# Mixer stages: order of the branch products, their banks, the operand splits and the inverse steps

## The edit

Five things are done in each mixer. (1) The delta branch's four tiles and the output projection share a plan in which the branch tiles use the four banks that are no acc bank, the filler matmuls before the delta branch and before the output projection are dropped, and each branch tile is announced when its own half unit is used, where both tiles of a unit were announced at its end. (2) The transposes of the delta output move from behind the fourth tile of the HGRN2 branch to ahead of it. (3) ACT and DVE split both transposed outputs straight from the PSUM tile. (4) In the level steps, DVE's inverse step goes ahead of the gather of a level, and the start of the inverse goes ahead of the first half gate of level 2 where it went ahead of the second. (5) One small copy on ACT moves ahead of a logarithm.

```diff
@@ Plan
+    def halves(self, name, j, half):
+        if j + half == 0:
+            self.unit[name] = self.units
+        if half == 0:
+            self.units += 1
+        self.tile[name, 2 * j + half] = self.tiles
+        self.ready.append(("unit_used" if half else "half_used", self.units))
+        self.open()
@@ Plan.stages
-            self.from_units(("branch_hg", l), 2, per=2)
+            self.halves(("branch_hg", l), 0, 0)
+            self.halves(("branch_hg", l), 0, 1)
+            self.halves(("branch_hg", l), 1, 0)
             self.from_chip(("dn_T", l), 2)
-            self.from_units(("branch_dn", l), 2, per=2)
+            self.halves(("branch_hg", l), 1, 1)
+            self.banks(FOUR)
+            self.halves(("branch_dn", l), 0, 0)
...
             self.operand(("out", 4 + l))
-            self.banks(FOUR)
             self.out_units(4 + l, 0, 1, 2, 3)
@@ PE, mixer2
-                branch("branch_hg", 0)
+                branch("branch_hg", 0, 0, 0)
+                branch("branch_hg", 0, 0, 1)
+                branch("branch_hg", 0, 1, 0)
                 pe.wait_ge(sems["dn_out"], l + 1)
                 for j in range(2):
                     turn4(T[("dn_T", l)] + j, lambda b: dn_o[:, b % 2, hd(2 * j + b // 2)])
-                keep_warm(open_tile(T[("branch_dn", l)]), 2)
-                branch("branch_dn", 2)
-                out_proj(4 + l)
+                branch("branch_hg", 0, 1, 1)
+                for j in range(2):
+                    for half in range(2):
+                        branch("branch_dn", 2, j, half)
+                for j in range(4):
+                    out_unit(4 + l, j)
@@ PE, no longer called
-            def out_proj(n):
-                await_drained(("out", n))
-                keep_warm(acc[0], 2)
-                for j in range(4):
-                    out_unit(n, j)
@@ ACT
-            def take_turned_rows(t, dst, gain_col):
+            def split_turned_rows(t, q, gain_col):
                 act.wait_ge(*ready(t))
-                A(dst, bank[plan.bank[t]][:, :], ACT.Identity, scale=gain_col).then_inc(tile_taken[plan.bank[t]], 1)
+                A(pair(xT_hi, q), bank[plan.bank[t]][:, :], ACT.Identity, scale=gain_col).then_inc(sems["x_hi"], 1)
...
+                take(T[("ba", l)], baT[0:16, :], lambda ps: ps[0:16, 0:S])
                 A(soft, e, ACT.Ln, bias=1.0).then_inc(sems["hg_num"], 1)
                 act.wait_ge(sems["hg_num"], l + 1)
-                take(T[("ba", l)], baT[0:16, :], lambda ps: ps[0:16, 0:S])
...
                 for j in range(2):
-                    take_turned_rows(T[("dn_T", l)] + j, pair(oT_dn, j), head_gain(l, 0))
-                for j in range(2):
-                    act.wait_ge(*taken(T[("dn_T", l)] + j))
-                    split_pair(("branch", l), 2 + j, pair(oT_dn, j))
+                    split_turned_rows(T[("dn_T", l)] + j, 2 + j, head_gain(l, 0))
@@ DVE
+            def split_turned_rows(l, name, q0, gain_col):
+                for j in range(2):
+                    dve.wait_ge(sems["x_hi"], 4 * plan.sets[("branch", l)] + q0 + j + 1)
+                    V.scalar_tensor_tensor(pair(xT_lo, q0 + j), bank[plan.bank[plan.tile[(name, l)] + j]][:, :], gain_col,
+                                           pair(xT_hi, q0 + j).bitcast(F32), ALU.mult, ALU.subtract).then_inc(sems["x_lo"], 1)
+                dve.wait_ge(sems["x_lo"], 4 * plan.sets[("branch", l)] + q0 + 2)
+                for j in range(2):
+                    dve.sem_inc(tile_taken[plan.bank[plan.tile[(name, l)] + j]], 1)
@@ DVE, levels
                 for k in range(LEVELS + 2):
+                    if k in NEAR_AFTER_LEVEL:
+                        near_step(next(rows))
                     if 0 < k <= LEVELS:
                         gather(l, k)
-                    if k in NEAR_AFTER_LEVEL:
-                        near_step(next(rows))
                     prepare(k)
                     for g, half in GATE_AT[k]:
-                        if half == 1 and k == 2:
+                        if half == 0 and k == 2:
                             near_start()
@@ DVE, after the HGRN2 tiles are merged
                     if j == 1:
                         feed(U[("branch_hg", l)])
+                    if j == 2:
+                        split_turned_rows(l, "dn_T", 2, head_gain(l, 0))
                 feed(U[("branch_hg", l)] + 1, halves=(0,))
-                for q in range(2, 4):
-                    split_pair(("branch", l), q, pair(oT_dn, q - 2))
                 feed(U[("branch_hg", l)] + 1, halves=(1,))
```

More of the change, by code:

```diff
@@ L125, in open, with from_units @@
         self.tiles += 1
-    def from_units(self, name, n, per=1):
+    def from_units(self, name, n):
         self.unit[name] = self.units
@@ L131, in from_units @@
             self.units += 1
-            for _ in range(per):
-                self.ready.append(("unit_used", self.units))
-                self.open()
+            self.ready.append(("unit_used", self.units))
+            self.open()
[6 more added lines that the diff above has]
+        self.ready.append(("unit_used" if half else "half_used", self.units))
+        self.open()
     def operand(self, name):
@@ L332, in stages @@
             self.operand(("branch", l))
-            self.from_units(("branch_hg", l), 2, per=2)
+            self.halves(("branch_hg", l), 0, 0)
+            self.halves(("branch_hg", l), 0, 1)
+            self.halves(("branch_hg", l), 1, 0)
             self.from_chip(("dn_T", l), 2)
-            self.from_units(("branch_dn", l), 2, per=2)
+            self.halves(("branch_hg", l), 1, 1)
+            self.banks(FOUR)
+            self.halves(("branch_dn", l), 0, 0)
+            self.halves(("branch_dn", l), 0, 1)
+            self.halves(("branch_dn", l), 1, 0)
+            self.halves(("branch_dn", l), 1, 1)
             self.operand(("out", 4 + l))
-            self.banks(FOUR)
             self.out_units(4 + l, 0, 1, 2, 3)
@@ L684, in build @@
         mtmp = region(6144, KT, S)
-        oT_hg = region(0, 4, S)
-        oT_dn = region(1024, 4, S)
         conv = region(18432, 4, S)
@@ L1528, in mixer2 @@
                     i.then_inc(sems["tile_ready"], 1)
-                def branch(name, q0):
-                    for j in range(2):
[L1532 to L1547, removed]
@@ L1550, in mixer2, with branch @@
-                branch("branch_hg", 0)
+                def branch(name, q0, j, half):
+                    high = open_high(U[(name, l)] + j, half, 4)
+                    low = None
+                    ps = open_tile(T[(name, l), 2 * j + half])
+                    for f in range(2):
+                        dst, cs = ps[:, f * S:(f + 1) * S], slice(f * P, (f + 1) * P)
+                        for k in range(4):
+                            if j + half + f == 0 and k % 2 == 0:
+                                await_x(("branch", l), q0 + k // 2)
+                            for d in range(2):
+                                mm(dst, high[:, k, cs], x2[d][:, 2 * q0 + k, :], start=(k + d == 0), stop=False)
+                        if low is None:
+                            low = open_low(U[(name, l)] + j, half, 4)
+                        for k in range(4):
+                            i = mm(dst, low[:, k, cs], x2[0][:, 2 * q0 + k, :], start=False, stop=(k == 3))
+                    i.then_inc(sems["unit_used" if half else "half_used"], 1)
@@ L2113, in mixer2 @@
                         for j in range(2):
[L2114 to L2117, removed]
+                            split_turned_rows(T[("hg_T", l)] + j, j, head_gain(l, 1))
                     if v == LEVELS - 1:
@@ L2931, in mixer2 @@
                     if v == LEVELS - 1:
-                        for q in range(2):
-                            split_pair(("branch", l), q, pair(oT_hg, q))
+                        split_turned_rows(l, "hg_T", 0, head_gain(l, 1))
                     def first_rows(g):
@@ L3008, in mixer2 @@
                 for j in range(4):
-                    t = T[("branch_hg", l)] + j
+                    t = T[("branch_hg", l), j]
                     dve.wait_ge(*ready(t))
@@ L3014, in mixer2 @@
                         feed(U[("branch_hg", l)])
+                    if j == 2:
+                        split_turned_rows(l, "dn_T", 2, head_gain(l, 0))
                 feed(U[("branch_hg", l)] + 1, halves=(0,))
-                for q in range(2, 4):
-                    split_pair(("branch", l), q, pair(oT_dn, q - 2))
                 feed(U[("branch_hg", l)] + 1, halves=(1,))
                 for j in range(4):
-                    t = T[("branch_dn", l)] + j
+                    t = T[("branch_dn", l), j]
                     dve.wait_ge(*ready(t))
                     V.tensor_tensor(pair(mtmp, j), pair(gates, j), bank[plan.bank[t]][:, :], ALU.mult).then_inc(tile_taken[plan.bank[t]], 1)
-                    dve.wait_ge(*taken(T[("branch_hg", l)] + j))
-                    dve.wait_ge(*taken(T[("branch_dn", l)] + j))
```

(2 more changed lines are left out.)

## What the kernel has to compute

```python
def _mixer(h, ...):
    p = h @ w_in                       # projections: qkv, z, beta, a, hq, hf, hi, hgate, two gates
    ...
    o_dn = gated delta rule in both directions, summed    # needs inverse(I + A) of 128 x 128 triangles
    o_dn = _gated_rmsnorm(o_dn, z, dn_norm)
    ...
    o_hg = HGRN2 scan in both directions, summed
    o_hg = _gated_rmsnorm(o_hg, hgate, hg_norm)
    merged = (jax.nn.sigmoid(gate_dn) * (o_dn @ w_branch_dn)
              + jax.nn.sigmoid(gate_hg) * (o_hg @ w_branch_hg))
    return merged @ w_out
```

## Baseline

| what | value |
|---|---|
| time, median of 3 runs | 2196.31 us (2193.26 to 2199.18) |
| the profiled execution's own time | 2193.73 us |
| span of that execution | 2191.9 us |
| mean granted TensorE clock | 0.994 |
| PE busy (matmul) | 2134.3 us, 97% |
| DVE busy | 1608.7 us, 73% |
| ACT busy | 1168.5 us, 53% |
| POOL busy | 102.0 us, 5% |
| chain that ended last, by engine | PE 83%, DVE 8%, ACT 6%, DMA 2%, issue 2% |
| weight transfers | 324 of 1024 KB, 4.8 us from issue to landing |

### One profiled run, no edit

One profiled execution on the slowest core, in us unless ns is written; L12 is line 12 of the kernel. 1 busy time (PEld: TensorE's weight loads), 2 busy tenths in 40 slices (PEclk: granted clock), 3 DMA queues, 4 the chain that ended last, 5 costly groups with the idle time before them and its releaser, 6 DMA issues.

```text
span 2191.9 us, 36906 instructions
## 1 busy us (share of the span) xinstructions
PE 2134.3 (97%) x14122; PEld 1909.8 (87%) x14122; DVE 1608.7 (73%) x2567; ACT 1168.5 (53%) x1862; POOL 102.0 (5%) x93
## 2 busy tenths in 40 slices
PE   9999989999999999999999998999999999999998
PEld 7888969888888899798888998988888999988887
DVE  6668866766886675667667787776877787777877
ACT  5445556544454456565444487535444487545444
POOL 0000000000400000000000102200000002100000
PEclk9999999999999999999999999999999999999999
DMA  7554424555655554344554443224555443224553
GB/s 281 188 187 168 171 96 154 177 204 203 212 196 192 191 188 158 121 163 160 190 191 173 155 154 109 85 77 145 188 189 190 154 154 103 91 78 164 192 189 137
DMA packets 51850, 357.21 MB, mean 163 GB/s; under 512 B 6032, under 2 KB 6672, under 8 KB 10256
## 3 DMA queue, kind: packets, MB, share of 16 engines
q1 hardware_dynamic: 47360, 342.54, 43.9%
q0 software_dynamic: 3088, 10.71, 1.5%
q10 hardware_dynamic: 1280, 2.24, 0.3%
HBM read 354.42 MB, written 1.05 MB: 162 GB/s over the span
## 4 chain that ended last, share of the span: by engine, by line
PE 83%; DVE 8%; ACT 6%; DMA 2%; issue 2%; DVEq 0%; SPq 0%; ACTq 0%
PE tile L907 21%; PE acc L973 13%; PE tile L910 11%; PE acc L976 6%; PE tile L892 5%; PE tile L926 3%; PE tile L895 3%; DVE ring_lo L2173 2%; PE acc L892 2%; DMA ring<-weights 2%; ACT w_hi L1621 2%; PE acc L959 1%; PE tile L931 1%; PE tile L1303 1%; PE tile L1141 1%
## 5 line engine op out<-in xcount | busy, mean ns | idle before, releaser
L2173 DVE TENSOR_TENSOR ring_lo<-ring,w_hi 128x1024 fp32r<-128x1024 f32 x648 | 786.0, 1234 | 404.9 <-ACT w_hi L1621 401.6
L1621 ACT ACTIVATE w_hi<-ring 128x1024 fp32r<-128x1024 f32 x648 | 658.0, 1055 | 684.4 <-DMA ring<-weights 501.8
L907 PE MATMUL tile<-xT_parts,w_hi 128*128 128x512 f32 x2064 | 515.3, 392 | 0.0
L907 PEld LDWEIGHTS tile<-xT_parts,w_hi 128*128 128x128 f32 x2064 | 374.6, 189 | 69.3
L910 PEld LDWEIGHTS tile<-xT_parts,ring_lo 128*128 128x128 f32 x2064 | 281.6, 190 | 20.1
L910 PE MATMUL tile<-xT_parts,ring_lo 128*128 128x256 f32 x2064 | 287.8, 282 | 0.0
L973 PE MATMUL acc<-w_hi,hidden_lo 128*128 128x512 f32 x480 | 187.6, 391 | 0.0
L973 PE MATMUL acc<-w_hi,hidden_hi 128*128 128x512 f32 x480 | 187.4, 390 | 0.0
L892 PE MATMUL tile<-xT_parts,w_hi 128*128 128x256 f32 x1040 | 138.8, 287 | 0.0
L892 PEld LDWEIGHTS tile<-xT_parts,w_hi 128*128 128x128 f32 x1040 | 130.3, 193 | 1.0 <-issue 0.8
L976 PE MATMUL acc<-ring_lo,hidden_hi 128*128 128x512 f32 x480 | 128.3, 389 | 0.0
(11 more groups left out here) (371 smaller groups left out, 3186.0 us busy)
## 6 DMA issues: line engine op xcount, KB each, us to landing
ring<-weights SPq DMA_DIRECT2D x324, 1024.0 KB, 4.8
work<-ln_g_rows POOLq DMA_DIRECT2D x8, 512.0 KB, 5.1
work<-ln_b_rows POOLq DMA_DIRECT2D x8, 512.0 KB, 6.0
work<-rpb POOLq DMA_DIRECT2D x8, 219.0 KB, 6.0
x<-x_in SPq DMA_DIRECT2D x1, 1024.0 KB, 5.5
work<-mem_in ACTq DMA_DIRECT2D x1, 1024.0 KB, 6.6
out<-x SPq DMA_DIRECT2D x2, 512.0 KB, 2.6
const<-consts SPq DMA_DIRECT2D x1, 672.0 KB, 14.1
```

Of the source, the lines that this page charges most:

```text
L907: mm(ps[:, :], high[:, k, :], xT_parts[:, :, k, :], start=(k == 0), stop=False)
L1621: A(high_of(u, h), half_of(ring, u, h), ACT.Copy).then_inc(sems["w_hi"], 1)
L2173: V.tensor_tensor(half_of(ring_lo, u, h), half_of(ring, u, h), high_of(u, h).bitcast(F32), ALU.subtract).then_inc(sems["w_lo"], 1)
```

## Expected

In the mixers PE was taken to set the end, so its idle time and filler matmuls counted. Gains of 10 + 3.2 + 1.5, about 14.5 us, gave 2182 us, range 2177 to 2189.

## Measured

New time over old: 0.9912, so faster.

| what | before | after |
|---|---|---|
| time, median of the runs compared | 2194.78 us (2191.73 to 2199.18, 4 runs) | 2173.64 us (2171.66 to 2180.45, 4 runs) |
| ratio after to before | | 0.9912, 95% interval 0.9898 to 0.9925 |
| span of the profiled execution | 2191.9 us | 2178.6 us |
| its own time, and mean granted clock | 2193.73 us, 0.994 | 2180.45 us, 0.991 |
| PE busy | 2134.3 us | 2132.0 us |

The ratio makes it 19.3 us faster. The profiled execution of the kernel after is the longest of its four; the other three took 2171.66 to 2173.74 us at a granted clock of 0.997 or 0.998. So the two spans differ by 13.3 us only. Read stretch by stretch, the traces account for the 13.3 us and show what this execution lost against the other three.

What follows compares the result with a forecast made beforehand.

Steps and rivals of the forecast that it cites:

- The start of the projection: Start of the output projection, both mixers: PE's idle time and fillers there nearly all go, 10 us gained.
- The transposes of the delta output: Ahead of the delta branch: the fourth HGRN2 tile covers the transposes, some waiting stays; 1.6 us per mixer, 3.2 us.
- The start of the inverse: Level steps: PE's 2.8 us wait only moves later, to the second inverse row or level 4; nothing gained.
- An inverse step ahead of a gather: Late levels: one wait of about 1.2 us per mixer goes, perhaps half in the second; 1.5 us.
- The rival for a slower time: Level 4 stalls 5.9 us in both mixers, gained starts lost to unsplit weights: about 2206 us; slower by over 0.3%, 0.02.

## Looking back

### Why the forecast was too small

The forecast was 2182 us, 14.5 us less than the 2196.3 known then, in a range of 2177 to 2189. Measured were 2173.64 us and a ratio of 0.9912 (0.9898 to 0.9925), 19.3 us. The direction and the largest term were right; one step of the reasoning failed (that the start of the inverse gains nothing), and two terms were too small. Term by term the intervals of the traces give 11.1, 2.8, 3.0 and 2.5 us, where the forecast had 10, 3.2, 0 and 1.5. Of the 8.4 us between 2182 and 2173.64 these terms are 4.9 us, and 1.5 us are the starting point, as the kernel before had a median of 2194.78 us in the runs compared; the last 2 us lie within the spread of four runs.

The main cause of the outcome is the start of the output projection in each mixer. The change removes PE's wait for DVE to drain the delta branch tiles out of the banks that the projection needs, and the filler matmuls behind it. With this place alone changed the kernel took 2181.53 us against 2193.85 us; with it alone put back into the changed kernel, 2187.55 us against 2173.64 us. Of the 19.4 us that the intervals add up to, 11.1 are here.

**The start of the projection: right, but sized too low.** The forecast counted 10 us: 5.6 us in the first mixer and 4.4 us in the second, where it took the overlap of the fillers with the first products off. The intervals give 6.25 and 4.83 us. That is the wait and the whole length of the filler group, 2.87 + 3.40 and 2.87 + 1.96 us: the first eight products start 0.6 us before the fillers' record ends, but take 2.47 and 2.41 us instead of 2.00. So the overlap was no saving. The filler group was longer in the first mixer because of the granted clock, 0.76 over the 7 us from the start of the wait, where it was 1.00 in the second; the forecast had that difference in its rows. With the place put back alone, the clock was 0.76 behind both waits and the two intervals cost 13.0 us (13.9 us by the medians of the times). The forecast was right that the projection's operand and weights are in time: no wait stands ahead of it.

Two steps take the wait away. With only the banks put back, PE waited 1.5 us in each mixer; with the announcement by whole units as well it waited 2.87. Announced by halves, the tiles reach DVE earlier, and it has less left to do when the last branch product ends. Whether the four banks alone would have taken all 2.87 us was not run.

**The transposes of the delta output: right.** The forecast counted 3.2 us and expected a rest, because ACT's split stands behind a weight split that waits for its transfer. The interval shrank by 1.4 us in each mixer, 2.8 us, and PE still waits 0.9 us for the operand.

**The start of the inverse: the step that failed.** The forecast carried the 5.88 us of eight masked copies over to their new place, said that the same DVE work precedes the first inverse step, and that PE would only wait later: no gain. Measured were 1.4 us in the first mixer and 1.6 in the second, 3.0 us. It took a duration from the row as if it belonged to the instruction. It belonged to the place. In the kernel before, the copies start at 1357.06 us and GpSimd multiplies from 1358.74 us for 2.46 us. This is GpSimd's row in the kernel before:

```profile
1358.74 2.46 POOL L3122 TENSOR_TENSOR work<-work 128x1024 f32<-128x1024 f32 x1 [5.93 <-ACT work L1968]
```

The view of one line shows minimum, median and maximum of the single copies, in ns; first the kernel before, then the one after:

```profile
L2850 DVE COPY_PREDICATED work<-hmask,work x16: 445/452/2476, 1357.1 to 1855.0; 128x256 f32<-128x256 uint8 x16
```

```profile
L2862 DVE COPY_PREDICATED work<-hmask,work x16: 446/453/457, 1352.9 to 1845.5; 128x256 f32<-128x256 uint8 x16
```

A copy takes 0.45 us. One of the eight took 2.48 us in each mixer, the fifth, which began 0.3 us after the product and ended 0.3 us after the product's end:

```profile
1359.02 2.48 DVE L2850 COPY_PREDICATED work<-hmask,work 128x256 f32<-128x256 uint8 x1
```

Moved ahead, all eight are done before the product starts. DVE's timeline of the kernel after:

```profile
1352.95 3.86 DVE L2862 COPY_PREDICATED work<-hmask,work 128x256 f32<-128x256 uint8 x8 [0.24 <-DVE work L2845]
...
1358.08 1.22 DVE L2736 TENSOR_TENSOR work<-work 128x1024 f32<-128x1024 f32 x1
...
1361.49 1.37 DVE L2749 COPY_PREDICATED work<-hmask,tile 128x512 f32<-128x512 uint8 x2
...
1363.09 1.81 DVE L2734 TENSOR_TENSOR work<-work 128x1024 f32<-128x1024 f32 x1
```

That the product is the cause was shown directly: the kernel before, with the product held back until the copies were done and nothing else touched, had copies of 3.87 us and a wait of 0.79 us for the first inverse row instead of 2.8. The rest of the argument held in kind: the wait did move to the second and third inverse rows, where PE now waits 2.1 us in each mixer. But 2.0 us of DVE time had gone from in front of them, less 0.6 us that a pair difference lost to the later product (1.81 us for 1.22). That leaves 1.4 us per mixer, about the 3.0 us of the two intervals.

The Trainium skill has the rule, in "SBUF — State Buffer", section "Who interferes with whom": a VectorE instruction with two inputs in SBUF contends with a GpSimd instruction that reads SBUF, and the port pair that they share is "an exclusive lock". The traces agree: the copy that began during a product of 2.46 us took 2.48 us. The same section says that a VectorE instruction with at most one SBUF input, outside the modes that use two ports, does not contend. The trace agrees here too: the two gathers in the fence above take their data from PSUM and took 1.37 us while GpSimd multiplied from 1361.33 us, against 1.36 us for the same gathers in the kernel before, where no product ran beside them.

**An inverse step ahead of a gather: right in kind, sized too low.** The forecast counted 1.5 us for one wait of 1.2 us and perhaps half of it in the second mixer, which is 1.8. The kernel before had a wait of this length at level 7 in both mixers (1.16 and 1.14 us), and both intervals there shrank by 1.25 us, 2.5 us together. With the gathers alone put back, the wait of 1.13 us was there again in the first mixer and the second had one wait of that kind more.

**The rival for a slower time** was a stall of 5.9 us at level 4 for the later pair differences. They were later, by 3.3 us between their ends at 1356.0 and 1359.3 us, but PE stood idle for only 0.3 us ahead of level 4. The 2206 us given for it is a slip besides: 2196.3 and two times 5.9 make 2208.

**The granted clock** moved the times by as much as the smaller terms, and the forecast did not speak of it. In the 18 runs of the kernel before it was 0.990 to 0.995, at 2200.6 to 2191.3 us; in four runs of the changed kernel 0.991, 0.997, 0.998 and 0.998, at 2180.5 and about 2173 us. Waits of PE of 2.8 to 2.9 us were followed by a stretch at 1.2 GHz in 7 of 12 places in the traces, and the 1.9 us wait ahead of the first level in 9 of 16, where the first level's matmuls took 5.44 instead of 3.81 us. Such stretches also lie among the small matmuls of the inverse blocks, with no wait of PE over 0.7 us: in the kernel before, the clock was 0.82 and 0.76 over 7 us there. And the changed kernel with the gathers put back has one more wait in each mixer, yet a clock of 0.998 to 0.999. That removing the waits also raised the clock is argued from these counts and was not isolated.

### What to carry to other kernels

A duration in a row belongs to the instruction and to what ran beside it: before a slow group is moved, look at the minimum and maximum of its single instructions, and at what GpSimd does in the same microseconds. If a next stage needs a set of banks, keep the last tiles of the stage before out of it, and announce each tile when its own products end, not with its neighbour. And when a wait of PE is taken off, count the whole length of the fillers behind it, and look whether the clock is lower there in the rows: it can be, and the place is then worth more.

### What the runs showed of the hardware

- One masked copy on DVE of 128 x 256 f32, with mask and data in SBUF, took 2.48 us instead of 0.45 us when it began 0.3 us after a GpSimd product of 128 x 1024 f32 that takes 2.4 us. It was one copy of eight in both mixers of the three kernels with the old place of the copies. GpSimd is held up too: the same product took 3.32 us when it began 0.2 us after a weight split on DVE (two inputs in SBUF, 1.22 us).
- After 2.87 us of idle PE, the granted clock over the 7 us from the start of the wait was 0.76 in three of six places (first mixer of the kernel before, both mixers with the place put back), and 1.00 in the other three (second mixer of the kernel before, both mixers with the GpSimd product held back).
- Behind four filler matmuls that took 1.96 us at a clock of 1.00, the first eight projection products took 2.41 us instead of 2.00 us, though their records overlap by 0.6 us.
- In one execution of the changed kernel, PE ran a stretch of 25 us at a mean clock of 0.56, in the small matmuls of the inverse blocks and with PE busy for 24.5 of the 25 us; it cost about 6.7 us. The other three executions, at clocks of 0.997 and 0.998, cannot have held such a stretch. One of 10.2 us at 0.50, with PE busy for 10.0 us, stands in the trace of the kernel before with the GpSimd product held back.
